# Gate and up projections of the routed experts: two weight blocks per TensorE pass in place of one

## The chip, the cores and the metric

One Trainium2 chip, of which this program uses one core. The metric is the device time of one execution in microseconds (us); the time of the kernel before is the median of three runs. Engines: PE is TensorE (its weight loads are shown apart as PEld), DVE is VectorE, ACT is ScalarE, POOL is GpSimd, SP is SyncE, which here only issues DMAs.

## The reference

The model is a two-layer diffusion backbone over 640 tokens (128 context, 512 latent) of width 1024. All that matters here is its last sub-layer, the expert feed-forward network of layer 1: each token goes to its 2 best of 8 experts, and an expert has a hidden width of 1408.

```
def swiglu(h, w_gu, w_down):
    gt, up = jnp.split(h @ w_gu, 2, axis=-1)
    return (jax.nn.silu(gt) * up) @ w_down

top_p, top_i = lax.top_k(softmax(x @ router_w), 2)     # 640 tokens, 8 experts
gates = top_p / sum(top_p), spread over the 8 experts
for e in range(8):
    y = y + gates[:, e:e+1] * swiglu(x, w_gu[e], w_down[e])
```

All operands are float32. Products that need the precision are split: a weight or activation w becomes a leading part (rounded to the format float32r) and a rest (w minus the leading part), and three products replace one: lead times lead, rest of x times lead of w, lead of x times rest of w.

## The kernel before, in words

The program is written by hand for each engine: each engine has its own instruction stream, and semaphores join them. Everything before the expert stage (about 1,640 us) is untouched by the change.

**Items.** The router's counts are turned into items of up to 256 slots, each for one expert. `pe_item(i, tiles)` (L2121) does an item with two tiles of 128 slots ("large", `tiles=2`) or one ("small", `tiles=1`); `pe_moe` (L2189) takes a large and a small one in turn as long as there are both, then what is left.

**Blocks of an item.** An item reads 17 weight blocks. Blocks 0 to 10 (EC = 11) are gate and up: block j holds, for each of the 8 chunks k of the 1024 inputs, 128 gate and 128 up columns (128 partitions x 2048, 1 MB). Blocks 11 to 16 are the down projection, three for each half of the 1024 outputs. Block b of every item lies in slot b mod 6 of a ring: slots 0 to 4 are `wring`, adjacent in memory, and slot 5 is a stretch of `cst`. For every block:

- SP loads it (`load_moe`, L526; order in `load_items`, L546). Block j from 6 on waits until the gate/up product of block j - 6 is complete (L530, L531). Blocks 0, 1 and 5 of the next item wait for the first half of the down projection, 2 and 3 for a third and two thirds of its second half (`w_used`), 4 for its end.
- ACT rounds it into the leading part (`act_whi`, L2068, `whi`, six buffers of 2048).
- DVE, or for the blocks in POOLS = (0, 1, 4, 7, 10, 13) POOL, subtracts to get the rest (`write_wlo`, L2083) into the slot's place in `wring_x` or `cst_x`.
- PE waits for the leading part (`pe_whi`) and for the rest (`pe_wlo`), as one or the other is needed.

**Gate and up.** For block j and each tile m, PE runs 16 passes on the leading part (8 chunks, two parts of x) and 8 on the rest. In a pass the slots' 128x128 part of x is the loaded weight and 256 columns of the block stream past it, into columns 0 to 255 of one bank of the accumulator (PSUM). Each pass has its own weight load:

```
mm(ps[:, s, m * 512:m * 512 + 256], xpart(part, k)[:, m * P:(m + 1) * P],
   w[:, k * 256:(k + 1) * 256], k + part == 0, False)
```

Then ACT takes silu of the gate columns into `sgE` (L2225), DVE multiplies by the up columns into `actf` (L2315), PE transposes `actf` (`turned`, L2125, one 128x128 transpose per tile), ACT rounds the transposed product (`act_ahi`, L2253) and DVE writes its rest (`dve_alo`, L2258). `turned(j - 2)` stands behind the passes of block j.

**Order.** PSUM is a ring of four slots of two banks. ITEM (L357) lists the uses of it in an item: gu0, gu1, then gu j and tr j-2 in turn, and at the end dn0, tr10, xt0 to xt3 (transposes of the next item's 256 rows of x), dn1: 28 uses. ACT and DVE walk the blocks in loops of their own (L2219, L2306); on ACT block j is silu(j), leading part of block j + 3, rounding of transposed block j - 2. The down projection (L2149 on) has 512 columns per pass, 33 passes per tile and half. All weight loads and passes are issued in one helper, L587.

**The first item.** POOL copies the 640 token rows into `hrow` (five pieces of 1024 columns, the last in `arena[:, 23296:24320]`) and scatters them to memory with ten indirect DMAs (`pool_rows`, L2264; semaphore `rows_dma`).

## Time and profile before

| | |
|---|---|
| median of 3 runs | 2452.94 us (2452.2 to 2458.84) |
| the profiled execution's own time | 2456.16 us |
| its span in the trace | 2454.3 us |
| mean granted clock of PE, share of full speed | 0.942 |
| instructions | 35066 |
| busy: PE, PEld, DVE, ACT, POOL | 89%, 79%, 44%, 35%, 20% of the span |
| the expert items: from 1666 to 2391 us of the span | 725 us |

How to read it. The trace gives each instruction a start and a length; PE's matmuls are pipelined, so that a busy PE is not a PE at its peak, and the distance between the starts of passes tells more than the length of one. Idle time of an engine is put down to what released it. A large item and a small one follow each other, so an average over the stage mixes the two.

### The profile page before, as it was taken

The numbers are of one execution on the slowest core, as the hardware profiler recorded it, in microseconds if no ns is written. First come the engines' busy times: TensorE is split into PE (matmuls) and PEld (weight loads), VectorE is DVE, ScalarE is ACT, GpSimd is POOL, SyncE is SP. The second block draws the span as 40 slices with busy tenths as digits, with TensorE's granted clock in tenths as the row PEclk, the third lists the DMA queues.
The fourth block names the chain that finished last, engine by engine and source line by source line (L and its number), as shares of the span: only waits on it lengthen the run. The fifth ranks groups of instructions, "written<-read, shape, count | busy, mean of one in ns | idle before, by whom it ended". The sixth has DMA issues, their size and how long they took to land.

```text
span 2454.3 us, 35066 instructions
## 1 busy us (share of the span) xinstructions
PE 2193.8 (89%) x14162; PEld 1948.5 (79%) x14163; DVE 1076.1 (44%) x1582; ACT 849.7 (35%) x1228; POOL 488.7 (20%) x283
## 2 busy tenths in 40 slices
PE   5999977848898999989989998968999999999983
PEld 3896756538767999989966588968899898998883
DVE  3521285635723222232221566352463744647774
ACT  4321254212114112231122144133463645546662
POOL 1100003552003000020000100033342433424541
PEclk9999998669999999999999999969999999999996
DMA  7126002821421212111211110026584876748885
GB/s 300 53 95 257 28 34 73 327 73 51 166 95 64 72 69 87 58 36 71 93 48 50 43 35 36 1 88 242 218 321 154 318 268 234 303 169 324 333 329 188
DMA packets 70838, 356.17 MB, mean 145 GB/s; under 512 B 12368, under 2 KB 18128, under 8 KB 38064
## 3 DMA queue, kind: packets, MB, share of 16 engines
q1 hardware_dynamic: 65200, 337.28, 36.9%
q0 software_dynamic: 5504, 16.88, 2.0%
q8 instruction: 111, 1.82, 0.3%
q14 instruction: 23, 0.19, 0.0%
HBM read 319.37 MB, written 34.77 MB: 144 GB/s over the span
## 4 chain that ended last, share of the span: by engine, by line
PE 50%; issue 22%; POOL 12%; DVE 9%; ACT 4%; DMA 2%; POOLq 0%; SPq 0%; DVEq 0%; ACTq 0%
PE ps L587 48%; POOL wring_x L2087 8%; DVE att L1033 2%; ACT tmp L1070 1%; POOL tmp L1246 1%; DVE tmp L1534 1%; POOL tmp L1248 1%; DVE tmp L1043 1%; ACT arena L1070 1%; POOL arena_x L1738 1%; DVE tmp L1474 1%; PE ps L730 1%; DMA xT<-in_x 1%; PE ps L1014 0%; DMA tmp<-tri_blocks 0%
## 5 line engine op out<-in xcount | busy, mean ns | idle before, releaser
L2087 POOL TENSOR_TENSOR wring_x<-wring,arena_x 128x2048 fp32r<-128x2048 f32 (+1 forms) x60 | 284.4, 4747 | 433.2 <-ACT arena_x L2081 433.2
L587 PE MATMUL ps<-arena_x,hT_x 128*128 128x256 f32 (+1 forms) x2536 | 347.4, 289 | 8.6 <-issue 7.6
L587 PE MATMUL ps<-arena_x 128*128 128x320 f32 (+2 forms) x1626 | 327.9, 345 | 24.3 <-DVE arena_x L2061 16.0
L587 PEld LDWEIGHTS ps<-arena_x,hT_x 128*128 128x128 f32 x2536 | 321.7, 194 | 11.7 <-issue 9.0
L2081 ACT ACTIVATE arena_x<-wring 128x2048 fp32r<-128x2048 f32 x153 | 284.1, 1857 | 100.4 <-DMA wring<-in_w_mgu 100.4
L587 PEld LDWEIGHTS ps<-arena_x 128*128 128x128 f32 x1626 | 267.3, 190 | 51.8 <-issue 19.0
L2087 DVE TENSOR_TENSOR wring_x<-wring,arena_x 128x2048 fp32r<-128x2048 f32 (+1 forms) x90 | 215.3, 2401 | 70.1 <-ACT arena_x L2081 70.1
L587 PE MATMUL ps<-hT,wring 128*128 128x320 f32 x832 | 232.3, 442 | 9.2 <-ACT hT L718 6.9
L587 PEld LDWEIGHTS ps<-hT,wring 128*128 128x128 f32 x832 | 161.5, 195 | 79.8 <-issue 15.2
L587 PE MATMUL ps<-tmp_x,arena_x 128*128 128x320 f32 x1024 | 165.0, 313 | 8.0 <-ACT hT L718 8.0
L587 PEld LDWEIGHTS ps<-tmp_x,arena_x 128*128 128x128 f32 x1024 | 156.0, 191 | 8.6 <-issue 8.4
L587 PE MATMUL ps<-tmp_x,wring_x 128*128 128x320 f32 x1024 | 161.3, 309 | 0.0
L587 PE MATMUL ps<-wring_x,hT_x 128*128 128x256 f32 x1120 | 151.1, 283 | 3.9 <-POOL wring_x L2087 3.9
L587 PE MATMUL ps<-hT_x,arena_x 128*128 128x320 f32 x960 | 152.2, 309 | 1.2 <-DVE arena_x L1107 0.7
L587 PEld LDWEIGHTS ps<-tmp_x,wring_x 128*128 128x128 f32 x1024 | 153.0, 188 | 0.1
L587 PEld LDWEIGHTS ps<-wring_x,hT_x 128*128 128x128 f32 x1120 | 141.5, 192 | 4.7 <-POOL wring_x L2087 4.7
L587 PEld LDWEIGHTS ps<-hT_x,arena_x 128*128 128x128 f32 x960 | 143.6, 188 | 1.6 <-DVE arena_x L1107 0.9
L1632 DVE SCALAR_TENSOR_TENSOR xT<-ps,modcol,xT 128x128 f32<-128x128 f32 (+2 forms) x72 | 27.2, 434 | 202.3 <-PE ps L587 202.3
L2225 ACT ACTIVATE expf<-ps 128x256 f32<-128x256 f32 x110 | 42.2, 384 | 205.3 <-PE ps L587 205.3
L1793 DVE TENSOR_TENSOR arena<-arena,ps 128x640 f32<-128x640 f32 x22 | 18.1, 821 | 213.3 <-PE ps L587 213.3
L2315 DVE TENSOR_TENSOR expf<-expf,ps 128x256 f32<-128x256 f32 x110 | 45.6, 414 | 129.6 <-ACT expf L2225 129.5
L587 PE MATMUL ps<-wring_x,arena_x 128*128 128x512 f32 (+2 forms) x306 | 81.9, 375 | 0.0
(328 smaller groups left out, 3004.3 us busy)
## 6 DMA issues: line engine op xcount, KB each, us to landing
wring<-in_w_mgu SPq DMA_DIRECT2D x105, 1024.0 KB, 6.7
wring<-in_w_mod SPq DMA_DIRECT2D x48, 1024.0 KB, 7.5
wring<-in_w_mdn SPq DMA_DIRECT2D x30, 1024.0 KB, 5.6
wring<-in_w_gu SPq DMA_DIRECT2D x22, 1024.0 KB, 4.8
wring<-in_w_mdn SPq DMA_DIRECT2D x20, 768.0 KB, 4.5
wring<-in_w_ev SPq DMA_DIRECT2D x14, 1024.0 KB, 5.3
rows<-arena SPq DMA_DIRECT2D x1, 12288.0 KB, 37.1
wring<-in_w_dn SPq DMA_DIRECT2D x16, 704.0 KB, 4.1
```

What stands on the lines that cost most here:

```text
L587: return nc.tensor.matmul(out, lhsT, rhs, start=first, stop=last)
L730: last = nc.tensor.matmul(pair(s)[:, half, :], ones, tc[:, k, half * HT:(half + 1) * HT], start=(i == 0), stop=(i == len(parts) - 1))
L1033: nc.vector.tensor_reduce(cells(i)[:, st_:st_ + 1], src, AX.X if items[i][1] == 0 else AX.XY, ALU.max, negate=True).then_inc(mx_ready, 1)
L1043: nc.vector.tensor_scalar(probs(i, 0)[:, 0:w], probs(i, 0)[:, 0:w], inv[:, 0:1], None, ALU.mult).then_inc(a_ready, 1)
L1070: nc.scalar.activation(dst, src, ACT.Exp, bias=cells(i)[:, st_:st_ + 1], accum_out=cells(i)[:, 2 + st_:3 + st_]).then_inc(ps_free[s], 1)
L1246: st.then(eng.tensor_tensor(part, L[:, k + 1:B32, k:k + 1].broadcast_to([NB, rest, n]), X[:, k:k + 1, 0:n].broadcast_to([NB, rest, n]), AL ...
L1248: last = eng.tensor_tensor(X[:, k + 1:B32, 0:n], X[:, k + 1:B32, 0:n], part, ALU.subtract)
L1632: last = nc.vector.scalar_tensor_tensor(xs, ps[:, s, at:at + b - a], modcol[:, bass.ds(c * 2 + (gate * 16 + grp), 1)], xs, ALU.mult, ALU.add)
L2081: nc.scalar.activation(whi[b % 6][:, 0:wsize(b)], wslot[s][:, 0:wsize(b)], ACT.Copy).then_inc(whi_ready, 1)
L2087: eng.tensor_tensor(wslot_x[s][:, 0:size], wslot[s][:, 0:size], whi[b % 6][:, 0:size].bitcast(F32), ALU.subtract).then_inc(ready, 1)
L2225: nc.scalar.activation(sgE[:, j % 2, :, :], pair(s, P), ACT.Silu).then_inc(silu_ready, 1)
L2315: nc.vector.tensor_tensor(actf[:, j % 2, :, :], sgE[:, j % 2, :, :], ps[:, s, :].rearrange("p (m n) -> p m n", m=2)[:, :, P:2 * P], ALU.mu ...
```

## The change

Blocks are taken in pairs: (0,1), (2,3), (4,5), (6,7), (8,9), and block 10 alone (EP = 6). One pass moves 256 columns of chunk k of each of two blocks, 512 in all, against the same loaded part of x, into a whole bank. The leading parts of a pair lie at an equal distance in every case (`whi_pairs`); for that, the buffers of leading parts are moved: that of block 3 (mod 6) to column 22016, where `sel` was, and so `hrow[4]` to `expf`. The rests of a pair lie side by side only where both are in `wring_x`: for the pair (4,5) the rest's passes stay at 256 columns each. silu, the product, the transposes' group, the rounding and the rest of the transposed product are done once per pair. A pair's load slots come free together, when the pair is complete. ACT takes the leading part of block 3 ahead of the first silu, and after the silu of pair p the leading parts of blocks 2p + 4 and 2p + 5. ITEM has 18 uses of PSUM in place of 28.

```
+EP = (EC + 1) // 2
...
-        whi = [exact(10240, 3, WB)[:, s, :] for s in range(3)] + [exact(0, 3, WB)[:, s, :] for s in range(3)]
+        whi = [arena_x[:, base:base + WB] for base in (10240, 10240 + WB, 10240 + 2 * WB, 22016, 0, WB)]
+        whi_pairs = [exact(10240, 2, WB), exact(9216, 2, 7680)[:, :, 5120:5120 + WB], exact(0, 2, WB)]
...
-        hrow = [tmp[:, t * D:(t + 1) * D] for t in range(4)] + [arena[:, 23296:24320]]
+        hrow = [tmp[:, t * D:(t + 1) * D] for t in range(4)] + [expf[:, 0:D]]
...
-        ITEM = (["gu0", "gu1"] + [x for j in range(2, EC) for x in (f"gu{j}", f"tr{j - 2}")]
-                + [f"tr{EC - 2}", "dn0", f"tr{EC - 1}"] + [f"xt{q}" for q in range(4)] + ["dn1"])
+        ITEM = (["gu0"] + [x for p in range(1, EP) for x in (f"gu{p}", f"tr{p - 1}")]
+                + ["dn0", f"tr{EP - 1}"] + [f"xt{q}" for q in range(4)] + ["dn1"])
...
             if j >= WS + 1:
-                full(sync, "moe", at(f"gu{j - WS - 1}"), turn)
+                full(sync, "moe", at(f"gu{(j - WS - 1) // 2}"), turn)
...
+            def turned(p):
+                done(nc.tensor, "moe", at(f"gu{p}"), i)
+                s = take("moe", at(f"tr{p}"), i)
+                for u in range(len(blocks_in_pair(p))):
+                    for m in range(tiles):
+                        last = nc.tensor.transpose(ps[:, s, (2 * u + m) * P:(2 * u + m + 1) * P], actf[:, m, u, :], ident)
                 last.then_inc(ps_full[s], 1)
...
+            for p in range(EP):
+                both = blocks_in_pair(p)
+                lead = [pe_whi(j, i) for j in both]
+                s = take("moe", at(f"gu{p}"), i)
                 for m in range(tiles):
                     for k in range(KD):
                         for part in range(2):
+                            x, a = xpart(part, k)[:, m * P:(m + 1) * P], slice(k * 256, (k + 1) * 256)
+                            if len(both) == 2:
+                                mm(gate_up_pair(s, m), x, whi_pairs[p % 3][:, :, a], k + part == 0, False)
+                            else:
+                                mm(ps[:, s, m * 512:m * 512 + 256], x, lead[0][:, a], k + part == 0, False)
+                rest = [pe_wlo(j, i) for j in both]
                 for m in range(tiles):
                     for k in range(KD):
+                        x, a = xpart(0, k)[:, m * P:(m + 1) * P], slice(k * 256, (k + 1) * 256)
+                        if len(both) == 2 and p % 3 < 2:
+                            first = wuse("moe", both[0], i)[0]
+                            last = mm(gate_up_pair(s, m), x, wring_x[:, first:first + 2, a], False, k == KD - 1)
+                        else:
+                            for u, w in enumerate(rest):
+                                last = mm(ps[:, s, m * 512 + u * 256:m * 512 + (u + 1) * 256], x, w[:, a], False,
+                                          k == KD - 1 and u == len(rest) - 1)
                 last.then_inc(ps_full[s], 1)
-                if j >= 2:
-                    turned(j - 2)
-            turned(EC - 2)
+                if p:
+                    turned(p - 1)
...
+                    act_whi(act, 3, i)
+                    for p in range(EP):
+                        n_u = len(blocks_in_pair(p))
+                        if p:
+                            done(act, "moe", at(f"gu{p - 1}"), i)
                         else:
+                            done(act, "moe", at(f"gu{EP - 1}"), i - 1)
+                            act.wait_ge(rows_dma, 16 * 2 * NT)
+                        s = full(act, "moe", at(f"gu{p}"), i)
+                        nc.scalar.activation(sgE[:, :, 0:n_u, :], gate_up(s)[:, :, 0:n_u, 0:P], ACT.Silu
+                                             ).then_inc(silu_ready, 1)
+                        if p < EP - 1:
+                            act_whi(act, 2 * p + 4, i)
+                            act_whi(act, 2 * p + 5, i)
+                        if p:
+                            act_ahi(act, p - 1, i)
                     act_whi(act, EC + 3, i)
+                    act_ahi(act, EP - 1, i)
...
+                    for p in range(EP):
+                        for b in (2 * p + 2, 2 * p + 3):
+                            if b <= EC and b not in POOLS:
+                                write_wlo(dve, b, i, wlo_ready)
+                        if p >= 2:
+                            dve_alo(dve, p - 2, i)
+                        dve.wait_ge(silu_ready, i * EP + (p + 1))
+                        if p:
+                            full(dve, "moe", at(f"tr{p - 1}"), i)
+                        else:
+                            dve.wait_ge(rows_dma, 16 * 2 * NT)
+                        s, n_u = R.use("moe", at(f"gu{p}"), i)[0], len(blocks_in_pair(p))
+                        nc.vector.tensor_tensor(actf[:, :, 0:n_u, :], sgE[:, :, 0:n_u, :],
+                                                gate_up(s)[:, :, 0:n_u, P:2 * P], ALU.mult).then_inc(ps_free[s], 1)
```

## Rows read from the trace of the kernel before

**Rows 1.** Busy time by stretch; each stretch is one item: large, small, small, small.

```profile
core 0: us, PE busy (x) PEld busy (x) DVE busy (x) ACT busy (x) POOL busy (x), PEclk, DMA share, GB/s
1819.67:1917.93 98.26, 97.72 (x700) 92.11 (x699) 37.59 (x39) 41.47 (x44) 34.52 (x8) 1.00 0.61 225
1917.93:1971.25 53.32, 51.44 (x359) 47.11 (x358) 42.45 (x39) 37.64 (x42) 22.44 (x5) 1.00 0.86 317
2273.65:2331.89 58.24, 53.73 (x359) 48.77 (x358) 42.94 (x39) 39.41 (x43) 29.22 (x7) 0.97 0.89 334
2331.89:2391.02 59.13, 54.18 (x358) 49.89 (x357) 42.44 (x39) 39.32 (x43) 26.88 (x6) 0.94 0.86 328
```

**Rows 2.** Groups by line and shape from 1500 us on: transposes, copies, leading parts.

```profile
L2129 PE MATMUL ps<-cst,expf 128*128 128x128 f32 x154 | 35.3, 280 | 7.7 <-DVE arena_x L2261 7.0
L2185 PE MATMUL ps<-cst,tmp 128*128 128x128 f32 x160 | 21.3, 276 | 5.4 <-DVE tmp L2299 5.4
L2081 ACT ACTIVATE arena_x<-wring 128x2048 fp32r<-128x2048 f32 x133 | 254.4, 1913 | 100.4 <-DMA wring<-in_w_mgu 100.4
L2225 ACT ACTIVATE expf<-ps 128x256 f32<-128x256 f32 x110 | 42.2, 384 | 205.3 <-PE ps L587 205.3
L2256 ACT ACTIVATE arena_x<-ps 128x256 fp32r<-128x256 f32 x110 | 40.4, 377 | 8.6 <-PE ps L2129 8.6
L2244 ACT ACTIVATE hT_x<-ps 128x512 fp32r<-128x512 f32 x40 | 21.8, 601 | 49.3 <-PE ps L2185 49.3
L2250 DVE TENSOR_TENSOR hT_x<-ps,hT_x 128x512 fp32r<-128x512 f32 x40 | 25.6, 681 | 0.0
```

**Rows 3.** Timeline of PE's weight loads, large items; start, length, engine, line, count.

```profile
1666.17 6.19 PEld L587 LDWEIGHTS ps<-arena_x,hT_x 128*128 128x128 f32 x32 [7.77 <-issue]
...
1843.25 3.90 PEld L587 LDWEIGHTS ps<-arena_x,hT_x 128*128 128x128 f32 x32
1847.07 1.99 PEld L587 LDWEIGHTS ps<-wring_x,hT_x 128*128 128x128 f32 x16
1849.01 0.24 PEld L2129 LDWEIGHTS ps<-cst,expf 128*128 128x128 f32 x2
1849.22 3.90 PEld L587 LDWEIGHTS ps<-arena_x,hT_x 128*128 128x128 f32 x32
...
1900.43 1.02 PEld L2185 LDWEIGHTS ps<-cst,tmp 128*128 128x128 f32 x8
...
1903.05 3.50 PEld L587 LDWEIGHTS ps<-arena_x 128*128 128x128 f32 x16
1906.60 1.77 PEld L587 LDWEIGHTS ps<-wring_x,arena_x 128*128 128x128 f32 x8
1908.41 3.59 PEld L587 LDWEIGHTS ps<-arena_x 128*128 128x128 f32 x16
1912.04 1.77 PEld L587 LDWEIGHTS ps<-wring_x,arena_x 128*128 128x128 f32 x8
1913.85 2.68 PEld L587 LDWEIGHTS ps<-arena_x 128*128 128x128 f32 x12
1916.57 1.32 PEld L587 LDWEIGHTS ps<-wring_x,arena_x 128*128 128x128 f32 x6
1917.93 2.09 PEld L587 LDWEIGHTS ps<-arena_x,hT_x 128*128 128x128 f32 x16
```

**Rows 4.** The same timeline in two small items, the second behind a small one.

```profile
1933.91 0.14 PEld L2129 LDWEIGHTS ps<-cst,expf 128*128 128x128 f32 x1 [1.21 <-DVE arena_x L2261]
...
2280.26 1.02 PEld L587 LDWEIGHTS ps<-wring_x,hT_x 128*128 128x128 f32 x8 [1.60 <-POOL wring_x L2087]
2282.47 3.44 PEld L587 LDWEIGHTS ps<-arena_x,hT_x 128*128 128x128 f32 x16 [1.19 <-issue]
```

**Rows 5.** Timelines of ACT, DVE and POOL around the same two items' starts.

```profile
2280.43 1.91 ACT L2081 ACTIVATE arena_x<-wring 128x2048 fp32r<-128x2048 f32 x1 [7.07 <-DMA wring<-in_w_mgu]
2282.99 1.92 ACT L2081 ACTIVATE arena_x<-wring 128x2048 fp32r<-128x2048 f32 x1 [0.37 <-DMA wring<-in_w_mgu]
...
1923.44 2.29 DVE L2087 TENSOR_TENSOR wring_x<-wring,arena_x 128x2048 fp32r<-128x2048 f32 x1 [1.33 <-ACT arena_x L2081]
1929.21 4.32 DVE L2087 TENSOR_TENSOR cst_x<-cst,arena_x 128x2048 fp32r<-128x2048 f32 x1 [1.29 <-ACT arena_x L2081]
...
2271.04 9.17 POOL L2087 TENSOR_TENSOR wring_x<-wring,arena_x 128x2048 fp32r<-128x2048 f32 x2 [9.21 <-ACT arena_x L2081]
```

**Rows 6.** DMA issues, KB each, median us to landing: 1923 to 1926, 1960 to 1964, 1966 to 1970, 1645 to 1665.

```profile
wring<-in_w_mgu SPq DMA_DIRECT2D x1, 1024.0 KB, 6.7
...
wring<-in_w_mgu SPq DMA_DIRECT2D x2, 1024.0 KB, 5.7
...
wring<-in_w_mgu SPq DMA_DIRECT2D x2, 1024.0 KB, 10.4
...
rows<-arena,att POOLq DMA_INDIRECT x2, 12.2
```

More of the change, by code:

```diff
@@ L2073, in act_whi @@
             if b >= WS + 1:
-                full(act, "moe", ITEM.index(f"gu{b - WS - 1}"), i)
+                full(act, "moe", ITEM.index(f"gu{(b - WS - 1) // 2}"), i)
             elif b in (0, 1, 5):
@@ L2119, in act_gathered, with blocks_in_pair, gate_up_pair, gate_up @@
                                  ).then_inc(ps_free[s], 1)
+        def blocks_in_pair(p):
+            return list(range(2 * p, min(2 * p + 2, EC)))
+        def gate_up_pair(s, m):
+            return ps[:, s, m * 512:(m + 1) * 512].rearrange("p (j n) -> p j n", j=2)
+        def gate_up(s):
+            return ps[:, s, :].rearrange("p (m j n) -> p m j n", m=2, j=2)
         def pe_item(i, tiles):
             at = ITEM.index
-            def turned(j):
-                done(nc.tensor, "moe", at(f"gu{j}"), i)
-                s = take("moe", at(f"tr{j}"), i)
-                for m in range(tiles):
-                    last = nc.tensor.transpose(ps[:, s, m * P:(m + 1) * P], actf[:, j % 2, m, :], ident)
+            def turned(p):
[4 more added lines that the diff above has]
+                        last = nc.tensor.transpose(ps[:, s, (2 * u + m) * P:(2 * u + m + 1) * P], actf[:, m, u, :], ident)
                 last.then_inc(ps_full[s], 1)
             done(nc.tensor, "moe", at("xt3"), i - 1)
-            for j in range(EC):
-                w, s = pe_whi(j, i), take("moe", at(f"gu{j}"), i)
+            for p in range(EP):
+                both = blocks_in_pair(p)
+                lead = [pe_whi(j, i) for j in both]
+                s = take("moe", at(f"gu{p}"), i)
                 for m in range(tiles):
@@ L2168, in pe_item @@
                     if half == 0 and b == 0:
-                        turned(EC - 1)
+                        turned(EP - 1)
                     if half == 1 and b < 2:
@@ L2218, in act_moe @@
                 with act.If(i < n):
-                    for j in range(EC):
-                        if j >= 2:
-                            done(act, "moe", at(f"gu{j - 2}"), i)
-                        else:
-                            done(act, "moe", at(f"gu{EC - 2 + j}"), i - 1)
-                        s = full(act, "moe", at(f"gu{j}"), i)
-                        nc.scalar.activation(sgE[:, j % 2, :, :], pair(s, P), ACT.Silu).then_inc(silu_ready, 1)
-                        act_whi(act, j + 3, i)
-                        if j >= 2:
-                            act_ahi(act, j - 2, i)
-                    act_ahi(act, EC - 2, i)
+                    act_whi(act, 3, i)
[3 more added lines that the diff above has]
+                            done(act, "moe", at(f"gu{p - 1}"), i)
+                        else:
+                            done(act, "moe", at(f"gu{EP - 1}"), i - 1)
[8 more added lines that the diff above has]
+                            act_ahi(act, p - 1, i)
                     act_whi(act, EC + 3, i)
-                    act_ahi(act, EC - 1, i)
+                    act_ahi(act, EP - 1, i)
                     act_whi(act, EC + 4, i)
```

42 lines of the change are left out of this document (13 added, 29 removed).

## The prediction, made before the changed kernel was run

> **What bounds the kernel now.** I read the busy time by stretch first, one stretch per item [rows 1]. In a large item PE is busy for 97.7 of 98.3 us at a granted clock of 1.00, that is at 2.4 GHz, and the DMA engines for 0.61. In a small item behind a large one PE is busy for 51.4 of 53.3 us with the DMA engines at 0.86; behind a small one an item takes 58.2 us, with PE waiting for 4.5 us and a clock of 0.97. So the stage is PE's, with a little waiting in small items. Next I read the groups by line [rows 2]: 160 transposes of x at 16 per item are 10 items, 154 transposes of the product at 11 per tile are 14 tiles: 4 large and 6 small items. They alternate up to the eighth, and the last two are small ones behind a small one.
>
> Then the timeline of the weight loads, since a load stands ahead of each pass and the distances between starts are the real cost [rows 3]. With 256 columns, 48 passes take 1849.01 - 1843.25 = 5.76 us, 120.0 ns each. With 512 columns, in the down projection, 16 take 3.63 us, the next 8 1.81 and the next 12 2.72: 226.7 ns each. (Only the first 16 behind a gap take 221.9.) At 2.4 GHz the columns alone are 106.7 and 213.3 ns, so that a pass costs 13.3 ns beyond its columns in both shapes.
>
> The timelines of the small items tell what PE waits for [rows 4]: 1.21 us for DVE before a transpose; behind a small item 1.60 us for POOL's rest of block 1, then for block 2, after which 16 loads stretch over 3.44 us where they take 2.0 otherwise.
>
> PE's own work, from these prices: a small item has 264 gate/up passes (31.7 us), 66 down passes at 225.5 on average (14.9; 66 passes from 1903.05 to 1917.93), 11 transposes at some 0.105 (1.2) and the turning of x (1900.43 to 1903.05, 2.6): 50.4 us. A large one has 63.4 + 29.8 + 2.3 + 2.6 = 98.1 of the 98.3 measured. So large items hold no wait, small ones 2.9 us behind a large one and 7.8 or more behind a small one.
>
> **The passes.** Per tile, 5 pairs x 16 leading passes and 4 pairs x 8 rest passes, 112 in all, take the place of 224; the rest of (4,5) and block 10 stay as they are. Each saves 240.0 - 226.7 = 13.3 ns. 14 tiles x 112 x 13.3 ns = **20.9 us**, all on PE's path. No row shows a pass whose 512 columns come from two places. Bounds: 221.9 ns, the pass behind a gap (28.4 us saved), and 240 ns, the two passes it replaces (nothing saved). I take 226.7, since the down passes read a moving operand of the same size and type from the same buffers, and the two runs of 256 columns are each as long as a whole pass is now.
>
> **ACT and DVE per pair.** Silu and rounding go from 2 x 0.38 us to one of about 0.60, the product and its rest from 2 x 0.41 to about 0.68 (the 128x512 rows) [rows 2]. ACT in a small pair has then 0.6 + 2 x 1.91 + 0.6 = 5.0 us against PE's 24 x 0.2267 + 0.2 = 5.65. It was 2.7 against 2.98 per block. Both are off the path while PE is fed: 0 us.
>
> **Waits in a small item behind a large one.** I set PE's start at 0 (1917.93). Pair (0,1) ends at 5.4; both rests are there, made during the down projection. Block 3's leading part, now ahead of the silu, is not late. Block 4, issued at about 0.2 and landing 6.7 us later, is rounded by 8.8, block 5 by 10.7, and PE wants them at 11.1. Of the rests, POOL's for block 4 is ready at 13.4, DVE's for block 5 at 15.0 if it takes 4.3 us beside POOL as now [rows 5]; PE wants them at 14.7: a wait of 0.3. Blocks 6 and 7 are issued together at about 6.5. Two issued together show a median of 5.7 us [rows 6], which puts the second at about 7.2 after the first's issue: 13.8. Rounded by 15.7, POOL's rest of 7 by 20.4; PE wants it at 20.7. Blocks 8 and 9 go to DVE and stay ahead. Behind DVE's rest of block 11 the product of pair (8,9) is late by some 0.9 us for its transposes. Together 1.3 us of waiting instead of 2.9, since the small delays behind `turned` come 6 times instead of 11. I book 1.5 x 4 items = **6.0 us**.
>
> **The two small items behind a small one.** Pair (0,1) cannot begin its rests before POOL has both: POOL ends at 2280.21 [rows 5], PE's leading passes at 2273.65 + 3.63 = 2277.3, a wait of 2.9 us (now 1.6 for block 1). Pair (2,3) needs the leading part of block 3 as well. It landed at 2282.99 [rows 5] and is rounded at 2284.9, while pair (0,1) is done at 2282.0: another 2.9 us. With 0.6 later on and 1.5 for the lower clock behind such waits, as in the 16 loads of 3.44 us [rows 4], that is 7.9 us where 7.8 are now: 0, with 3 us either way.
>
> **Large behind small, three times.** The leading passes on pair (0,1) take 7.3 us, longer than POOL's two rests need, and block 3 is rounded at about 10.8, when the pair ends (10.9): 0, at worst 0.5 each.
>
> **Loads.** Blocks 6, 8, 10, 12 and 14 are issued one block later than now, the odd ones as now. SP's list is in order: the load of x behind block 10 and all down blocks move along. In large items a pair gives 11.3 us per two loads: hidden. If that cover were gone, a block late by d costs d once per pair.
>
> **The first item's scatter.** ACT and DVE now wait for `rows_dma` ahead of the first silu and product, with all their later rounding queued behind. The last scatter is issued at about 1660.7 and takes 12.2 us [rows 6], landing at 1672.9; the first pair is full at 1666.17 + 10.9 = 1677 at the earliest [rows 3]. 0 us. Moving the buffers of block 3 and of `hrow` changes no size.
>
> **Sum.** 20.9 + 6.0 = 26.9 us off the profiled execution's 2456.2: 2429.3. The median of the runs lies 3.2 below that execution, so the forecast is **2426 us**.
>
> **Rival 1: the 13.3 ns belongs to each run of 256 columns, not to the pass.** For it: no row has a pass with two runs. Against it: the same 13.3 ns in both shapes. A pass then costs 240 ns, only the 6 us of waits are gained, and the time is 2447. The Trainium skill, TensorE: Matmul & The Clock Gate, section Back-to-back issue gap, bears on it in another way: it puts the isolated distance at the columns' time plus about 2.5 ns, of which a merger could save no more than 14 x 112 x 2.5 ns = 3.9 us, an estimate from that page. The rows have 13.3 where it has 2.5, and the sum goes by the rows.
>
> **Rival 2, slower: two slots coming free together make the loads late.** From a pair's end to the rest of the pair three later: 0.5 us to issue, the landing of the second block, 1.9 for ACT, 4.6 for POOL. PE covers two pairs and 16 leading passes, 2 x 5.65 + 3.63 = 14.9 us. So it decides where the second block lands over 7.9 us after the issue; it costs more than the passes give (3.5 us per small item) from some 9.1 us on. In the bursts at an item's change 10.4 us are on record [rows 6]. If that held throughout, each round would wait 2.5 us, three rounds per small item and six items 45 us: 2456 - 3 + 24 = 2477. Against it: 6.7 us when loads are spread, and the loads to be done per pair (2 MB in 5.65 us, 370 GB/s) are only a little above the 334 of the stretch.
>
> **Rival 3: half way.** The waits at the starts of small items grow and the clock falls behind them: two or three times 1.5 us at most items, 10 to 15 us in all, 2436 to 2442.
>
> **How the numbers follow.** Forecast 0.76 (2417 to 2436), rival 1 0.12 (2441 to 2449), rival 2 0.05, rival 3 0.07. From 2416, where the cheap pass or fewer waits lead, to 2440 about 8 in 10 are held. No change means within 0.3% (7.4 us), about what a measurement of this kernel can tell. Faster takes the forecast, rival 3 and less than half of rival 1: 0.88; the rest of rival 1 and the gentle end of rival 2 are 0.07; slower 0.05.
>
> **What would show it.** In the profile after: in large items 48 passes on 512 columns per 10.9 us; 227 ns between starts right, 240 rival 1. Large items of 95.3 us, small ones of some 50.3 behind large ones and of 55 to 58 behind small ones. The waits of PE for POOL's rest at small items' starts of 2 to 3 us; DMA landings of the second block of a pair at 7 to 8 us, and from 9 us on with PE waiting at pair (6,7) rival 2. ACT waiting for the DMA in the middle of small items would be its first sign. The sum is wrong if large items gain other than 3 us each: nothing else works there.

## The result, and the profile after

The changed kernel takes **2448.62 us** (median of 19 runs, 2441.79 to 2455.85), the kernel before, on the same chip, 2457.19 (19 runs, 2444.31 to 2471.71). The ratio is 0.9967, with a 95% interval of 0.9951 to 0.9982: some 8 us gained, between 4 and 12. Forecast were 27 and a range of 2416 to 2440, so the prediction was wrong: the sign held, about a third of the size came. The time measured lies outside the stated range, on the side of a smaller gain.

The profiled executions differ by less (spans 2454.0 and 2454.3 us), because code that the change doesn't touch runs differently long: the first gate/up load starts at 1674.06 us after, at 1666.17 before, and in the variants below between 1660.15 and 1675.81. What follows the last item took 59.8 us after, 63.3 before, and 59.5 and 63.8 in two variants of the kernel before, so nothing there is put down to the change either. The measure of the change is the stage of the ten items: **724.84 us before, 720.18 after**, 4.7 less, which lies inside the interval of the medians' difference. Each stage is that of one profiled execution. It is split by item, from the first gate/up load of one to that of the next.

| us | large items 2 to 4 | 4 small, behind large | 2 small, behind small |
| --- | --- | --- | --- |
| before | 98.26, 98.26, 98.25 | 53.06, 53.32, 52.95, 52.94 | 58.24, 59.12 |
| predicted | 95.3 | 50.3 | 55 to 58 |
| after | 95.39, 95.42, 95.36 | 55.33, 54.54, 54.94, 54.60 | 58.74, 58.23 |

Large items gained what was forecast, 11.4 us over four (the first went from 100.44 to 97.63). Small ones behind large ones lost 7.1 us over four, where 12 of gain were forecast. Those behind small ones are as before.

Busy time by stretch in the kernel after, the four items that answer to [rows 1]:

```profile
1825.00:1922.41 97.41, 96.87 (x485) 81.89 (x484) 42.15 (x30) 42.19 (x35) 35.30 (x8) 1.00 0.61 231
1922.41:1976.95 54.54, 50.93 (x247) 41.91 (x246) 44.53 (x29) 37.31 (x32) 20.72 (x5) 0.97 0.82 309
2277.27:2336.01 58.74, 52.55 (x247) 42.75 (x246) 43.95 (x29) 38.86 (x33) 28.54 (x7) 0.94 0.86 331
2336.01:2394.24 58.23, 51.21 (x246) 41.85 (x245) 44.74 (x29) 38.86 (x33) 25.48 (x6) 0.97 0.88 333
```

In the second line PE is busy for 3.6 us less than the item lasts (1.9 before), at a granted clock of 0.97 (1.00 before). DVE is busier (44.5 against 42.5), though it has fewer and no larger operations to do. The first stretch was cut 2 us before that item's first load, so its length isn't the item's.

Timeline of PE's weight loads in a large item after, to be laid beside [rows 3]:

```profile
1837.90 7.21 PEld L589 LDWEIGHTS ps<-arena_x,hT_x 128*128 128x128 f32 x32
1845.15 3.59 PEld L589 LDWEIGHTS ps<-wring_x,hT_x 128*128 128x128 f32 x16
1848.78 0.59 PEld L2141 LDWEIGHTS ps<-cst,expf 128*128 128x128 f32 x4
```

48 passes on 512 columns take 1848.78 - 1837.90 = 10.88 us, 226.7 ns each, the price taken. That a pass writes and reads two separate runs of 256 columns costs it nothing that shows here.

The same engine in the small item that starts at 1922.41:

```profile
1933.63 3.50 PEld L589 LDWEIGHTS ps<-arena_x,hT_x 128*128 128x128 f32 x16
1937.57 0.19 PEld L589 LDWEIGHTS ps<-wring_x,hT_x 128*128 128x128 f32 x1 [0.45 <-DVE cst_x L2089]
...
1944.84 1.68 PEld L589 LDWEIGHTS ps<-wring_x,hT_x 128*128 128x128 f32 x8 [1.64 <-POOL wring_x L2089]
...
1954.50 1.03 PEld L589 LDWEIGHTS ps<-wring_x,hT_x 128*128 128x128 f32 x8
1957.57 0.20 PEld L2141 LDWEIGHTS ps<-cst,expf 128*128 128x128 f32 x2 [2.03 <-DVE arena_x L2290]
1957.79 2.03 PEld L589 LDWEIGHTS ps<-arena_x 128*128 128x128 f32 x8
1959.91 1.61 PEld L589 LDWEIGHTS ps<-cst_x,arena_x 128*128 128x128 f32 x4
```

Three waits: 0.45 us for block 5's rest, 1.64 for block 7's, 2.03 ahead of the transposes of pair (8,9). Behind the last the clock is down: 12 loads take 3.7 us. What the third one waits for stands on the other engines, same item, DVE first and then POOL:

```profile
1932.51 5.01 DVE L2089 TENSOR_TENSOR cst_x<-cst,arena_x 128x2048 fp32r<-128x2048 f32 x1 [2.92 <-ACT arena_x L2083]
...
1938.04 2.28 DVE L2089 TENSOR_TENSOR wring_x<-wring,arena_x 128x2048 fp32r<-128x2048 f32 x1
...
1942.21 6.93 DVE L2089 TENSOR_TENSOR wring_x<-wring,arena_x 128x2048 fp32r<-128x2048 f32 x2 [0.70 <-ACT arena_x L2083]
...
1952.17 4.07 DVE L2089 TENSOR_TENSOR cst_x<-cst,arena_x 128x2048 fp32r<-128x2048 f32 x1 [1.84 <-ACT arena_x L2083]
1956.17 0.68 DVE L2290 TENSOR_TENSOR arena_x<-ps,arena_x 128x512 fp32r<-128x512 f32 x1
1956.77 0.67 DVE L2347 TENSOR_TENSOR expf<-expf,ps 128x512 f32<-128x512 f32 x1
...
1958.61 4.26 DVE L2089 TENSOR_TENSOR wring_x<-wring,arena_x 128x2048 fp32r<-128x2048 f32 x1
...
1930.75 4.62 POOL L2089 TENSOR_TENSOR wring_x<-wring,arena_x 128x2048 fp32r<-128x2048 f32 x1 [9.41 <-ACT arena_x L2083]
1939.44 5.34 POOL L2089 TENSOR_TENSOR wring_x<-wring,arena_x 128x2048 fp32r<-128x2048 f32 x1 [4.07 <-ACT arena_x L2083]
1949.47 4.63 POOL L2089 TENSOR_TENSOR wring_x<-wring,arena_x 128x2048 fp32r<-128x2048 f32 x1 [4.68 <-ACT arena_x L2083]
1957.23 3.48 POOL L2089 TENSOR_TENSOR wring_x<-wring,arena_x 128x1536 fp32r<-128x1536 f32 x1 [3.13 <-ACT arena_x L2083]
```

Add start and length. POOL's rests end at 1935.37, 1954.10 and 1960.71; the DVE rests begun meanwhile end at 1937.52, 1956.24 and 1962.87, that is 2.15, 2.14 and 2.16 us later each time, whenever they were issued. A rest alone takes DVE 2.28. So it is not slowed down beside POOL: it **waits until POOL is done, then runs**. The other way round too: DVE holds from 1938.04 to 1940.32, and POOL's rest issued within ends 4.46 us behind that. The product (L2347, 0.67 us, one operand in PSUM) pays nothing. DVE works in a fixed order, so with block 11's rest (1952.17) held by POOL, the product of pair (8,9) behind it came at 1956.77, and PE's transposes 0.13 us behind its end. The profile names L2290; the product ended later and is what released them. By the Trainium skill, SBUF — State Buffer, section Who interferes with whom, a DVE instruction with two inputs in SBUF and a GpSimd instruction that reads SBUF exclude each other for a whole instruction, first come first served; the three distances here agree. The test is g3 below, where POOL's rests are cut to 64 columns. The groups of DVE's rests over the ten items, first after, then in g3, with the mean length in ns behind the busy time:

```profile
L2089 DVE TENSOR_TENSOR wring_x<-wring,arena_x 128x2048 fp32r<-128x2048 f32 x79 | 216.0, 2749 | 47.0 <-ACT arena_x L2083 47.0
L2089 DVE TENSOR_TENSOR cst_x<-cst,arena_x 128x2048 fp32r<-128x2048 f32 x20 | 93.9, 4695 | 49.5 <-ACT arena_x L2083 49.3
...
L2089 DVE TENSOR_TENSOR wring_x<-wring,arena_x 128x2048 fp32r<-128x2048 f32 x78 | 177.5, 2288 | 52.8 <-ACT arena_x L2083 52.8
L2089 DVE TENSOR_TENSOR cst_x<-cst,arena_x 128x2048 fp32r<-128x2048 f32 x20 | 45.9, 2293 | 63.5 <-ACT arena_x L2083 63.5
```

Without POOL's long rests no rest of DVE is stretched any more.

Behind a small item, the start of the item at 2277.27:

```profile
2283.84 2.98 PEld L589 LDWEIGHTS ps<-wring_x,hT_x 128*128 128x128 f32 x8 [2.99 <-POOL wring_x L2089]
2286.96 3.57 PEld L589 LDWEIGHTS ps<-arena_x,hT_x 128*128 128x128 f32 x16
...
2284.93 1.91 ACT L2083 ACTIVATE arena_x<-wring 128x2048 fp32r<-128x2048 f32 x1 [0.65 <-DMA wring<-in_w_mgu]
```

The wait is 2.99 us (2.9 forecast); then 8 loads take 3.1 instead of 1.8. The second wait that was forecast, 2.9 us for block 3, is absent here: ACT has block 3 rounded at 2286.84, and PE, done with pair (0,1), goes on at 2286.96. In the other item of this kind it is 1.53 us. Later in this item PE waits 1.68 us for block 7's rest and 2.02 ahead of the transposes of pair (8,9), as in the items behind large ones.

### The profile page after: what moved, and what is told of

Same layout as the page of the kernel before. It is cut to its first block, busy times and chain, and to the rows that moved or that the text cites. A ratio compares the mean times of both kernels' runs of the same rounds, so it can differ in the third digit from the quotient of the medians.

```text
span 2454.0 us, 31440 instructions
## 1 busy us (share of the span) xinstructions
PE 2188.8 (89%) x12594; PEld 1874.6 (76%) x12595; DVE 1114.7 (45%) x1482; ACT 842.8 (34%) x1128; POOL 479.1 (20%) x283
## 4 chain that ended last, share of the span: by engine, by line
PE 50%; issue 22%; POOL 13%; DVE 9%; ACT 4%; DMA 2%; POOLq 0%; SPq 0%; DVEq 0%; ACTq 0%
PE ps L589 49%; POOL wring_x L2089 9%; DVE att L1035 2%; ACT tmp L1072 1%; POOL tmp L1248 1%; POOL tmp L1250 1%; DVE tmp L1045 1%; ACT arena L1072 1%; POOL arena_x L1740 1%; DVE tmp L1476 1%; DVE tmp L1536 1%; PE ps L732 1%; DMA xT<-in_x 0%; PE ps L1016 0%; POOL rows L2304 0%
## 5 line engine op out<-in xcount | busy, mean ns | idle before, releaser
L2089 POOL TENSOR_TENSOR wring_x<-wring,arena_x 128x2048 fp32r<-128x2048 f32 (+1 forms) x60 | 273.8, 4570 | 434.9 <-ACT arena_x L2083 434.9
L589 PE MATMUL ps<-arena_x 128*128 128x320 f32 (+2 forms) x1626 | 333.6, 349 | 22.8 <-DVE arena_x L2063 14.4
L589 PE MATMUL ps<-arena_x,hT_x 128*128 128x512 f32 (+2 forms) x1416 | 319.5, 373 | 8.9 <-issue 7.8
L589 PEld LDWEIGHTS ps<-arena_x,hT_x 128*128 128x128 f32 x1416 | 250.5, 190 | 52.6 <-issue 9.5
L2089 DVE TENSOR_TENSOR wring_x<-wring,arena_x 128x2048 fp32r<-128x2048 f32 (+1 forms) x90 | 235.0, 2633 | 53.9 <-ACT arena_x L2083 53.9
L589 PE MATMUL ps<-wring_x,hT_x 128*128 128x512 f32 (+1 forms) x672 | 152.9, 358 | 12.5 <-POOL wring_x L2089 11.0
L589 PEld LDWEIGHTS ps<-wring_x,hT_x 128*128 128x128 f32 x672 | 119.6, 190 | 35.7 <-POOL wring_x L2089 14.2
L2089 DVE TENSOR_TENSOR cst_x<-cst,arena_x 128x2048 fp32r<-128x2048 f32 x20 | 93.9, 4695 | 49.5 <-ACT arena_x L2083 49.3
L2250 ACT ACTIVATE expf<-ps 128x512 f32<-128x512 f32 (+1 forms) x60 | 33.7, 562 | 174.9 <-PE ps L589 174.2
```

Source lines behind the costliest of these rows:

```text
L589: return nc.tensor.matmul(out, lhsT, rhs, start=first, stop=last)
L2089: eng.tensor_tensor(wslot_x[s][:, 0:size], wslot[s][:, 0:size], whi[b % 6][:, 0:size].bitcast(F32), ALU.subtract).then_inc(ready, 1)
L2250: nc.scalar.activation(sgE[:, :, 0:n_u, :], gate_up(s)[:, :, 0:n_u, 0:P], ACT.Silu).then_inc(silu_ready, 1)
```

## The experiments

"Small, L" is the mean of the four small items behind large ones, "small, S" of the two behind small ones. The time is a median, or that of the one profiled run. Single times scatter by 10 us, as the kernel before does, so edits are judged by items and stage. These come from one profiled execution each: large items repeat within 0.2 us in all of the variants with merged passes, small ones scatter by up to 2 us within most executions and by 3.9 in g3, so a stage difference of under 1 us can't be told from none.

| kernel | edit | small, L | small, S | stage | time |
| --- | --- | --- | --- | --- | --- |
| before | | 53.07 | 58.68 | 724.84 | 2457.2 |
| after | | 54.85 | 58.49 | 720.18 | 2448.6 |
| g1_two_passes | two passes again | 53.93 | 58.19 | 727.05 | 2460.2 |
| b1_pool_short | before, POOL cut | 50.66 | 53.98 | 705.80 | 2427.7 |
| g3_pool_short | after, POOL cut | 52.40 | 57.65 | 708.76 | 2443.8 |
| h1_short_x | the same, x later | 52.19 | 56.10 | 704.67 | 2433.2 |
| k1_x_later | x behind block 11 | 54.88 | 58.04 | 719.36 | 2454.1 |
| k2_five_later | block 5 loaded later | 57.64 | 58.01 | 730.21 | 2458.6 |
| g5_pool_six | POOL makes 6, not 7 | 54.31 | 57.77 | 716.71 | 2442.9 |
| k6_dve_one | DVE makes block 1 | 54.92 | 58.17 | 719.72 | 2453.7 |
| g4_product_first | product first | 54.82 | 58.63 | 720.38 | 2454.1 |
| n2_only_13 | ACT rounds 13 later | 55.11 | 57.62 | 719.57 | 2442.1 |
| n1_product_and_13 | these two together | 53.41 | 55.55 | 708.53 | 2436.3 |
| k4_all | all of these, block 5 later | 54.29 | 54.90 | 710.64 | 2436.4 |
| **k5_five_kept** | all, block 5 as before | 52.16 | 55.84 | 704.20 | 2433.1 |
| m1_pool_seven | k5 without g5's edit | 52.62 | 56.32 | 706.93 | 2434.6 |
| m2_rest_first | k5 without g4's edit | 54.49 | 57.82 | 717.45 | 2442.8 |
| h2_five_short | k5, POOL cut | 50.84 | 55.48 | 698.05 | 2428.5 |
| b2_dve_one | before, DVE makes 1 | 53.16 | 57.44 | 722.73 | 2457.5 |
| b3_both | before, DVE makes 1, x later | 53.20 | 58.40 | 724.77 | 2460.4 |

**The passes apart from the pairs.** Everything by pair as in the change, but each 512-column pass split in two.

```diff
-mm(gate_up_pair(s, m), x, whi_pairs[p % 3][:, :, a], ...)
+for u, w in enumerate(lead):
+    mm(ps[:, s, m*512+u*256 : m*512+(u+1)*256], x, w[:, a], ...)
 ... (the rests' passes likewise)
```

> The changed kernel with its pairs, but each pass split again into two of 256 columns. If the gain of the change is the 13.3 ns per pass, large items go back from 95.4 to 98.3 us. Small items behind large ones: if their 54.5 to 55.3 us are set by waits for the rests of DVE and POOL, which run at their own pace, most of the 1.5 us of extra passes fills waits, and they stay at 54.5 to 56; if PE's passes set them, 56 to 57. If the 13.3 ns belonged to each run of 256 columns, nothing would change anywhere.

Large items are back at 98.23 us; the merged pass is their whole gain. Small items behind large ones got no longer (53.9, one of four at 55.2, against 54.9 with merged passes): there a faster PE buys nothing. With split passes PE comes later to the same suppliers: its waits for block 7's rest and ahead of the transposes of pair (8,9) are 1.11 and 1.75 us in the item at 1924.52 (1.64 and 2.03 after), and the granted clock over the item is 1.00 (0.97 after). The pairs by themselves cost some 0.9 us per item there, and the merged passes another 0.9.

**POOL's rests cut**, in either kernel. The rests of blocks 0, 1, 4, 7, 10 and 13 are left out but for 64 columns; PE takes the leading part in their place, at the same cost.

```diff
-s, size = wuse("moe", b, i)[0], wsize(b)
+s, size = wuse("moe", b, i)[0], 64 if b in POOLS else wsize(b)
```

> The changed kernel with POOL's six rests per item cut to 64 columns each; PE reads the leading part in place of those rests, so that its passes are the same in number and size. Left out: the true rests of blocks 0, 1, 4, 7, 10 and 13. If DVE is held up by POOL's long subtractions (DVE's rest of block 6 takes 6.7 us where 2.3 are its own), DVE's rests all take 2.3 us and small items behind large ones fall from 54.5-55.3 to 49 to 51 us. If late loads (slots coming free in pairs) make the waits, they stay above 54. Large items stay at 95.4. Small items behind small ones keep the wait for block 3: 53 to 56 instead of 58.5.

> The kernel before with the same cut of POOL's rests. Left out: the true rests of blocks 0, 1, 4, 7, 10 and 13. If DVE held up by POOL makes most of the 2.9 us of waits there too, small items behind large ones go from 53.0 to 51; against the same cut of the changed kernel they then show what the pairs are worth without POOL in the way: 1.5 us per small item or somewhat more. If the pairs have a cost of their own (late loads, the longer way over the product), the changed kernel with the cut is no faster than this one in small items. Large items stay at 98.3.

Both kernels get 2.4 us faster per small item behind a large one. POOL's rests thus hold either; the cut takes away both POOL's own 4.6 us per rest and DVE's waits for them, and doesn't tell the two apart. But what the pairs added is still there: 52.4 against 50.7, where the passes alone should have made it 1.5 less. ACT's timeline in g3 shows what is next, in the middle of a small item:

```profile
1931.45 1.92 ACT L2083 ACTIVATE arena_x<-wring 128x2048 fp32r<-128x2048 f32 x1 [1.36 <-DMA wring<-in_w_mgu]
1933.95 1.92 ACT L2083 ACTIVATE arena_x<-wring 128x2048 fp32r<-128x2048 f32 x1 [0.58 <-DMA wring<-in_w_mgu]
...
1947.62 1.92 ACT L2083 ACTIVATE arena_x<-cst 128x2048 fp32r<-128x2048 f32 x1 [3.10 <-DMA cst<-in_w_mdn]
```

The blocks land late, and the silu of the next pair stands behind the rounding that waits: rival 2's first sign. PE waits 2.92 us for the transposes of pair (8,9) there. The next runs ask how much it costs.

**The order of the loads.** x behind block 11 (k1), and the same with POOL cut (h1); block 5 between 3 and 4 (k2).

```diff
-for j in range(WS + 1, EC): load_moe(sync, j, turn, e)
+for j in range(WS + 1, EC + 1): load_moe(sync, j, turn, e)      (k1, h1)
 ... (the load of x)
-for j in range(EC, EC + 6): load_moe(sync, j, turn, e)
+for j in range(EC + 1, EC + 6): load_moe(sync, j, turn, e)      (k1, h1)
-for j in (0, 1, 5): load_moe(sync, j, turn + 1, e)              (k2)
-for j in (2, 3, 4): load_moe(sync, j, turn + 1, e)
+for j in (0, 1): load_moe(sync, j, turn + 1, e)
+for j in (2, 3, 5, 4): load_moe(sync, j, turn + 1, e)
```

> The changed kernel with the load of the next item's x (1 MB) issued behind block 11 in place of ahead of it. With POOL's rests cut, ACT still waited 3.1 us for block 11, with the silu of pair (8,9) queued behind, and PE 2.9 us for that pair's transposes. If loads that come in bursts are the second cause, block 11 lands 2 to 3 us earlier and small items behind large ones fall by 0.5 to 2 us from 54.9 (less than the whole wait, as DVE's rest of 11 still stands behind POOL's of 10). If only the exclusion of DVE and POOL counts, they stay within 0.3 us.

> Changed kernel with POOL's rests cut to 64 columns and the x load behind block 11. The rests of blocks 0, 1, 4, 7, 10 and 13 are left out but for 64 columns and PE takes the leading part instead, as in the earlier run with POOL's rests cut. If block 11 landing behind x is what holds small items once POOL is out of the way (PE waited 2.9 us for the transposes of pair (8,9)), small items behind large ones fall from 52.4 to 50 us. If the wait only moves to the next block, they stay at 52 to 52.5.

> The changed kernel with block 5 of the next item loaded behind its block 3 in place of ahead of its block 2. Blocks 2 and 3 should land some 2.5 us earlier. The two small items behind small ones wait at pair (2,3) for block 3; if that load is the cause, the wait of 1.5 us and more goes and both fall by 1 to 3 us from 58.5; the wait of 2.9 us for POOL's rest of block 1 stays. Small items behind large ones and large items stay within 0.5 us. If the start is set by POOL alone, nothing changes.

With POOL cut, ACT's wait for block 11 fell from 3.10 us (g3) to 0.60 (h1) in the second small item, and one of 1.98 for block 12 came. With POOL's rests in place the wait for block 11 had been 0.82, and in k1 it went while that for block 12 grew from 0.53 to 1.38. The stage got 4.1 us (h1) and 0.8 us (k1) shorter, almost none of it in small items behind large ones. In k2 block 5 is late itself: PE waits 1.46 us for its rest, and these items grow by 2.8 us. That order is better left as it is.

**Who makes which rest.** g5 swaps POOL's block 7 for 6. In k6 and, in the kernel before, b2, DVE makes block 1's rest ahead of y; b3 has x later as well.

```diff
-POOLS = (0, 1, 4, 7, 10, 13)
+POOLS = (0, 1, 4, 6, 10, 13)   (g5)
+POOLS = (0, 4, 7, 10, 13)      (k6, b2, b3)
 ...
 dve_xlo(dve, 3, i)
+write_wlo(dve, 1, i + 1, wlo_ready)   (k6, b2, b3)
 dve_y(dve, 1, i)
```

> The changed kernel with POOL making the rest of block 6 and DVE that of block 7, in place of the other way round. The two exclude each other's rests; with POOL first in line its 4.6 us begin 1.9 us earlier. If that exclusion makes PE's wait of 1.6 us in pair (6,7), it goes, and small items behind large ones fall by 1 to 2.5 us (with the clock), to 52.5 to 54 from 54.9. If late loads set the wait, under 0.5 us changes. Large items stay at 95.4.

> Changed kernel, with the rest of block 1 alone taken from POOL and made by DVE ahead of y. If two rests on POOL, made one behind the other while DVE is idle, set the first pair, then small items behind small ones take 55.5 to 56.5 us where 58.5 were; small ones behind large ones stay at 54 to 55. If block 3's late landing sets them, they stay above 57.5.

> Kernel before, with the rest of block 1 alone taken from POOL and made by DVE ahead of y. If POOL's two rests in a row at an item's start are what small items behind small ones wait for, these fall from 58.7 to 55.5 us in the kernel before too, small ones behind large ones stay at 53.1 give or take 0.5, stage 718 to 720. If the gain in the combined variant came from the pairs or from the order of the loads, the small items stay at 58 or more.

> Kernel before, without pairs, with two of the edits: block 1's rest on DVE ahead of y, and x loaded behind block 11. It tells how much of the combined variant's gain needs the pairs. If little: stage 715 or less. If the small items behind large ones stay at 52.5 to 53.5 and those behind small ones at 57: stage 719 to 722, and the large items' 11.4 us are the pairs' own part either way.

g5 gives 3.5 us, 1.8 of it in the first small item. In k6 PE waits only 0.55 and 0.80 us for block 1's rest in the two small items behind small ones, but then 4.13 and 3.74 us for block 3's leading part, in the first of them rounded 0.12 us before PE goes on: one wait in place of the other. b2's stage is 2.1 us shorter, which doesn't show in its time (ratio 1.0009, 0.9997 to 1.002), and b3 gains nothing in either (1.0015, 0.9997 to 1.0033): the kernel before gains nothing that can be told from these edits.

**The product first.** In g4 DVE makes block 11's rest behind the product of pair (8,9).

```diff
-if b <= EC and b not in POOLS: write_wlo(dve, b, i, wlo_ready)
+if b < EC and b not in POOLS: write_wlo(dve, b, i, wlo_ready)
 ... (the product)
+if p == EP - 2: write_wlo(dve, EC, i, wlo_ready)
```

> The changed kernel; only on DVE the rest of block 11 goes behind the product of pair (8,9) instead of ahead of it. If the order on DVE makes PE's wait of 2.0 to 2.4 us ahead of that pair's transposes and the slower clock behind it (about 1.3 us), small items behind large ones fall by 2.5 to 3.5 us, to about 51.5. If the rest of 11 is then late itself, the wait moves into the down projection and under 1 us is gained. If late loads are the cause, nothing changes.

The wait ahead of these transposes is gone and the stage is the same. PE's weight loads in the same item, then DVE and POOL:

```profile
1953.16 0.24 PEld L2141 LDWEIGHTS ps<-cst,expf 128*128 128x128 f32 x2
...
1956.99 0.14 PEld L2141 LDWEIGHTS ps<-cst,expf 128*128 128x128 f32 x1 [1.02 <-DVE arena_x L2290]
1957.10 1.68 PEld L589 LDWEIGHTS ps<-arena_x 128*128 128x128 f32 x8
1961.11 0.76 PEld L589 LDWEIGHTS ps<-wring_x,arena_x 128*128 128x128 f32 x4 [2.33 <-DVE wring_x L2089]
...
1956.79 4.27 DVE L2089 TENSOR_TENSOR wring_x<-wring,arena_x 128x2048 fp32r<-128x2048 f32 x1
...
1955.41 3.50 POOL L2089 TENSOR_TENSOR wring_x<-wring,arena_x 128x1536 fp32r<-128x1536 f32 x1 [3.64 <-ACT arena_x L2083]
```

POOL took up block 13's rest at 1955.41, 1.4 us ahead of DVE's for block 12, which PE needs first. DVE waited to 1958.91 and was done at 1961.06: PE's 2.33 us.

**All together (k4, k5), and edits taken out again (m1, m2, h2).** k4 has the product first, POOL's rests for blocks 0, 4, 6, 10 and 13 with block 1 on DVE, both changes of the loads' order, and ACT's rounding of block 13 moved behind that of the transposes of pair (8,9). k5 is k4 without the later block 5.

> The changed kernel with every cause met at once: POOL makes the rest of 6 and DVE those of 7 and 1, DVE makes the product of pair (8,9) ahead of the rest of 11, ACT takes the silu of block 10 ahead of the leading part of block 13, x is loaded behind block 11 and block 5 behind block 3. If exclusion, order and bursts are the causes together, small items behind large ones come to 50 to 52 us and those behind small ones to 54 to 56; with large ones at 95.4 the ten items take some 700 us in place of 720 and the whole kernel some 1.0% less than the one before (ratio 0.985 to 0.993). If the pairs have a cost that none of these touches, small items stay above 53.5 and the ratio at 0.995 or above.

> Changed kernel with x loaded behind block 11, POOL's rests on blocks 0, 4, 6, 10 and 13, DVE's of block 1 made ahead of y, block 12's rest behind the product of pair (8,9), and block 5 loaded where it was (with block 0 and 1). Theory (small items are set by the rests, of which DVE and POOL exclude each other, and by the landings of pairs of loads): block 5 in time gives back the 0.5 to 3 us that its late load cost, so small items behind large ones take 52.5 to 54 us, behind small ones 54.5 to 56, stage 705 to 709, 0.986 of the kernel before. Rival (the loads' total rate sets the small items, whatever their order): 54 us as in the changed kernel, stage 711 to 715.

> The combined variant with one of its edits undone: POOL makes the rest of block 7, not 6. Alone this edit gave 3.5 us in the ten items, all four together 16. If the edits cover one wait each and the waits lie one behind the other, undoing this one costs 3 to 4 us (stage 708). If the waits lie beside each other, so that each edit only uncovers the next, it costs 6 us or more (stage 710 and up, small items behind large ones 53.5 or more).

> The combined variant with one of its edits undone: DVE makes block 11's rest ahead of the product of pair (8,9) again. Alone the edit gave nothing (0.2 us lost). One behind the other: it costs nothing here either (stage 704). Beside each other: DVE's rest of 11 under POOL's rest of 10 holds the transposes of pair (8,9) again, 1 to 2 us per small item, stage 709 to 714.

> The combined variant with block 5 loaded early, and POOL's rests cut to 64 columns; the rests of blocks 0, 4, 6, 10 and 13 are left out but for 64 columns, and PE takes the leading part instead. If what is left in its small items (52.1 us behind a large one) is still DVE and POOL excluding each other, they fall to 49.5 us, PE's own work with the cheaper passes, and DVE's 6.1 us rests to 2.3. If it is the landing of pairs of loads, they stay at 51.5 to 52.5, with ACT waiting for the DMA in the middle of the item.

k4 has a ratio of 0.9902 to the kernel before (0.9873 to 0.993), k5 of 0.992 (0.9905 to 0.9935): both are faster than the kernel before and, by their intervals, than the changed one (0.9951 to 0.9982). k5's stage is **16.0 us shorter than after's**, where its edits, alone, gave 0.8 (k1), 3.5 (g5), 0.5 (k6), 0.6 (n2, below) and nothing (g4). m2 shows where the rest is: the product-first edit, worth nothing alone, is worth 13.3 us in k5. m1's is worth 2.7. So waits stood beside each other, and something in k5 opened the way for this one. h2 leaves out k5's rests on POOL: 1.3 us less per small item behind a large one, between 49.5 and 51.5, with ACT waiting 0.2 to 2.2 us for the DMA at several blocks.

**The pair of edits.** n2 has ACT's later rounding of 13 alone, n1 has it with the product first, and nothing else.

```diff
 if p < EP - 1:
     act_whi(act, 2 * p + 4, i)
-    act_whi(act, 2 * p + 5, i)
+    if p < EP - 2:
+        act_whi(act, 2 * p + 5, i)
+else:
+    act_whi(act, EC + 2, i)
```

> Changed kernel with ACT's rounding of block 13 later, alone. By the same theory this alone gives nothing: DVE's rest of 11 still holds the transposes of pair (8,9) for 2.0 to 2.4 us; stage 719 to 721. If it gives more than 3 us, POOL's rest of 13 alone was the wait.

> Changed kernel with two edits: the product of pair (8,9) ahead of DVE's rest of block 11, and ACT's rounding of block 13 behind the rounding of the transposes of pair (8,9), so that POOL's rest of 13 starts later and DVE's rest of 12 comes first. The first alone gave nothing, since DVE's rest of 12 then stood behind POOL's of 13 (PE waited 2.3 us for it). If these two waits lie beside each other and hide each other, both edits together take 2 to 2.5 us off each small item behind a large one (52.5), stage 707 to 712. If the loads set these items, they stay at 54 or more, stage 718 to 720.

Alone: 0.6 us less. Together: 11.7 less in the stage, half of it in the two small items behind small ones (ratio 0.9919 to the kernel before, 0.9902 to 0.9937). In n1, DVE and POOL in the same item, which starts at 1910.18:

```profile
1943.65 0.68 DVE L2350 TENSOR_TENSOR expf<-expf,ps 128x512 f32<-128x512 f32 x1
1944.24 2.29 DVE L2089 TENSOR_TENSOR cst_x<-cst,arena_x 128x2048 fp32r<-128x2048 f32 x1
...
1947.37 2.29 DVE L2089 TENSOR_TENSOR wring_x<-wring,arena_x 128x2048 fp32r<-128x2048 f32 x1
...
1947.51 5.51 POOL L2089 TENSOR_TENSOR wring_x<-wring,arena_x 128x1536 fp32r<-128x1536 f32 x1 [5.61 <-ACT arena_x L2083]
```

Both DVE rests take their bare 2.29 us, since POOL now comes 0.14 us too late for block 13 and does the waiting (5.51 us for what takes 3.50). PE then waits 0.64 us for it. This is the longest of n1's four such items (54.40 us, against 52.94 to 53.25 in the others): PE still waits 1.12 us for the transposes here, and 1.69 for a copy of DVE's later on (0.78 after). In the other three there is no wait for the transposes at all, and one of 1.4 to 2.0 us for a leading part of the down projection instead, behind which the clock stays at 1.00 over the item at 2059.98.

## Why the prediction was wrong

- **The passes, 20.9 us.** Price right (226.7 ns), the 11.9 us in large items came (11.4). The other 9 us, of six small items, rested on "all on PE's path". That failed: g1 shows that with dearer passes these items are not longer. PE's busy share of 51.4 in 53.3 us [rows 1] made them look like PE's. But a busy share tells how long PE works, not how far ahead its suppliers are: in pairs they were behind at three places of the item, so a faster PE only met them sooner, and waited longer.
- **Waits in small items behind large ones, 6.0 us.** This is the step that failed most: 2.9 us were to become 1.3, and the items grew by 1.8 us each. In the item shown PE waits 0.45 us for block 5's rest (0.3 forecast), 1.64 for block 7's (none forecast) and 2.03 ahead of the transposes of pair (8,9) ("late by some 0.9 us"), plus over 1 us of lower clock behind. DVE's 4.32 us beside POOL [rows 5] was carried over as a length, where it is a wait for the other's end; POOL's row of the kernel before, not read, has it, as the DVE rest ends at 1933.53, 2.15 us behind this one:

```profile
1926.74 4.64 POOL L2087 TENSOR_TENSOR wring_x<-wring,arena_x 128x2048 fp32r<-128x2048 f32 x1 [9.68 <-ACT arena_x L2081]
```

  For block 5 the borrowed length came right (ready at 15.1, forecast 15.0), since POOL stood at the same distance again. It missed where the distance had changed. Block 7's rest, "ready at 20.4", was ready at 1944.78 - 1922.41 = 22.4: the block was rounded at 17.0, not 15.7, and DVE held POOL for 0.7. m2 against k5 prices the order of DVE's rest of 11 and the product at 13.3 us over six items once nothing hides it.
- **Why pairs make it worse.** In both kernels PE has only the 24 passes of block 10, 2.9 us, between the end of the block or pair ahead of it and the transposes that wait for its product. The same place before, PE, then DVE, then POOL:

```profile
1949.70 1.97 PEld L587 LDWEIGHTS ps<-arena_x,hT_x 128*128 128x128 f32 x16
1952.98 0.14 PEld L2129 LDWEIGHTS ps<-cst,expf 128*128 128x128 f32 x1 [0.35 <-issue]
1953.31 0.14 PEld L2129 LDWEIGHTS ps<-cst,expf 128*128 128x128 f32 x1 [0.19 <-DVE expf L2315]
...
1949.15 3.39 DVE L2087 TENSOR_TENSOR cst_x<-cst,arena_x 128x2048 fp32r<-128x2048 f32 x1 [1.30 <-ACT arena_x L2081]
...
1945.61 4.77 POOL L2087 TENSOR_TENSOR wring_x<-wring,arena_x 128x2048 fp32r<-128x2048 f32 x1 [4.73 <-ACT arena_x L2081]
```

  POOL's rest of block 10 ended 0.68 us behind the start of these passes before, and 1.51 after (1954.10 against 1952.59); the product ended 3.49 us behind it before, and 4.85 after. So 0.8 us come from POOL's rest, later against PE, and the remaining 0.5 from DVE's operations of twice the size. This is read from the rows; no run takes it apart.
- **Small behind small, 0 give or take 3 us.** -0.2 each, so the number came, but in part by luck. The first wait is 2.99 us for 2.9, and the clock behind it cost 1.3 for 1.5. The 2.9 us booked for block 3 were absent in the first of the two items and 1.53 in the second, and the 0.6 booked for later was 1.68 for block 7's rest and 2.02 for the transposes in the first. k6 removed the wait for POOL and met block 3.
- **Large behind small 0, loads in large items hidden, the first item's scatter 0**: as forecast.
- **Rival 1** is refuted by the large items, although the measured time lies in its range (2441 to 2449): that is a coincidence, as the passes gave the large items their 11.4 us and the small ones gave back. **Rival 2** is there, small: in the item shown block 7 was rounded 1.3 us later than forecast, and once DVE and POOL are out of the way (g3, h1, h2) the waits for the DMA stand out. **Rival 3** named the direction, grown waits with the clock falling behind them, but put them at the items' starts. Behind large items they are in the middle and at the end of gate and up.

Open: what holds small items of h2 above PE's own 49 us. ACT's waits for the DMA are there in every one, but no run took the landings alone away. k5's share that is the load order's was not measured apart. The kernel before was not run with the product first or block 13 rounded later, so it isn't shown that their gain needs the pairs; its waits at that place are small (0.35 and 0.19 us above).

## What to carry to other kernels

A gain per instruction counts only where the engine itself sets the time and the others have slack to spare. Before booking it, remove work from PE's suppliers or slow PE down by the same amount (as g1 does) and see which items react. When an edit that removes a visible wait gives nothing, look for the wait beside it and remove both before giving up either: an edit that gave nothing and one that gave 0.6 us made 11.7 together. And a long instruction beside one on another engine should be read by its end: subtract the other's end before calling it slow.

## What was not expected of the hardware

- DVE and POOL exclude each other on subtractions with both operands in SBUF: ends 2.14 to 2.16 us behind POOL's end, whatever the start; 6.93 us for two rests of 2.28 (issued 2.57 us before POOL's end); and bare lengths, 2288 and 2293 ns on average over the stage, once POOL's rests are cut (g3). With an operand in PSUM the product kept its 0.67 to 0.69.
- A wait of 2 to 3 us can be followed by a lower clock, and need not be. After: 12 loads in 3.7 us at 1957.79, behind a wait of 2.03, where n1, which waited 1.12 us there, did 8 in 1.67 and then 4 in 0.76; the granted clock from 1958 to 1962 us was 0.63 after, and 1.00 from 1942 to 1950 us, around the same place, in n1. Behind the wait of 2.99 us it was 0.76 from 2280 to 2287 us. These two cost 1.1 and 1.3 us on top of what their rows say. But in g4 a wait of 1.02 and one of 2.33 us, with 8 loads between them, left the clock at 1.00 from 1958 to 1962 and from 1962 to 1966 us. No run here tells what decides it.
